# Conv module in two overlapped stages, and every weight load straight from the input

**Profile.** One profiled execution on the slowest core, in us unless ns is written; L12 is line 12 of the kernel. 1 busy time (PEld: TensorE's weight loads), 2 busy tenths in 40 slices (PEclk: granted clock), 3 DMA queues, 4 the chain that ended last, 5 costly groups with the idle time before them and its releaser, 6 DMA issues.

```text
span 15342.4 us, 151073 instructions; the slowest of 8 cores (15027.5 to 15342.4 us)
## 1 busy us (share of the span) xinstructions
PE 10392.0 (68%) x55556; PEld 5608.8 (37%) x55556; DVE 4599.7 (30%) x8604; ACT 1442.9 (9%) x3156; POOL 1527.9 (10%) x1924
## 2 busy tenths in 40 slices
PE   5665556566665786656788879866679997633455
PEld 2332323333332343323344435433335443422343
DVE  1115555111121115564111221355621122254111
ACT  1100000100001110001000011000010001100100
POOL 0110000011110110100111101000001110100111
PEclk8887777888887888877877778767677777766766
DMA  8998888999998998866999979845569998945678
GB/s 141 146 145 117 123 130 135 124 155 151 155 149 157 188 191 156 157 126 131 175 181 175 179 182 218 202 118 144 134 140 214 197 198 213 326 140 182 225 233 269
DMA packets 2093670, 2616.35 MB, mean 171 GB/s; under 512 B 251600, under 2 KB 1904720, under 8 KB 1905360
## 3 DMA queue, kind: packets, MB, share of 16 engines
q0 software_dynamic: 1789952, 2013.39, 76.0%
q1 hardware_dynamic: 302992, 593.30, 10.9%
HBM read 3081.59 MB, written 541.00 MB: 236 GB/s over the span
## 4 chain that ended last, share of the span: by engine, by line
DMA 44%; PE 31%; DVE 16%; issue 4%; ACT 3%; DVEq 1%; SPq 0%; ACTq 0%; POOLq 0%; POOL 0%
PE ps L324 17%; DMA sb_wb<-w_in_o 12%; DVE sb_RG L607 12%; PE ps L339 10%; DMA sb_wb<-w_in_e 9%; DMA wscr<-sb_wb 5%; DMA sb_wb<-wscr 4%; DMA sb_wb<-w_out_e 4%; DMA sb_wb<-w_out_o 3%; DMA sb_RG<-stpT 3%; DVE sb_RG L635 2%; PE ps L454 2%; DMA sb_wb<-pool_w 2%; PE ps L785 2%; DMA sb_RG<-stcT 1%
## 5 line engine op out<-in xcount | busy, mean ns | idle before, releaser
L324 PE MATMUL ps<-sb_hT,sb_wb 128*128 128x384 bf16 (+1 forms) x36864 | 6064.2, 334 | 1706.2 <-DMA sb_wb<-w_in_o 800.7
L324 PEld LDWEIGHTS ps<-sb_hT,sb_wb 128*128 128x128 bf16 x36864 | 3586.6, 108 | 4178.7 <-issue 2346.1
L339 PE MATMUL ps<-sb_wb,sb_yT 128*128 128x512 bf16 x10240 | 2603.4, 420 | 338.7 <-DMA sb_wb<-w_out_e 139.9
L607 DVE SCALAR_TENSOR_TENSOR sb_RG<-sb_RG,sb_cols 128x384 f32<-128x384 f32 x2880 | 1780.8, 618 | 307.8 <-DVE sb_RG L607 10.6
L339 PEld LDWEIGHTS ps<-sb_wb,sb_yT 128*128 128x128 bf16 x10240 | 1064.0, 105 | 1860.2 <-issue 1362.3
L344 DVE TENSOR_TENSOR sb_xres<-ps,sb_xres 128x512 f32<-128x512 f32 x1280 | 883.6, 691 | 1973.0 <-PE ps L339 1973.0
L298 POOL DMA_DIRECT2D sb_wb<-wscr x960 | 513.5, 535 | 5581.5 <-PE ps L324 3055.5
L646 PE MATMUL ps<-sb_RG,sb_ones_f 128*128 128x384 f32 (+1 forms) x256 | 152.0, 693 | 1347.5 <-ACT sb_RG L642 1121.8
L785 PE MATMUL ps<-sb_RG,sb_wb 128*128 128x384 bf16 (+1 forms) x4096 | 689.6, 337 | 310.0 <-DVE sb_RG L768 188.0
L794 DVE SCALAR_TENSOR_TENSOR sb_yT<-ps,sb_cols,sb_RG 128x384 bf16<-128x384 f32 (+1 forms) x256 | 141.1, 551 | 2495.2 <-ACT sb_RG L791 2474.5
L454 PE MATMUL ps<-sb_wb,sb_hT 128*128 128x512 bf16 x2560 | 654.9, 422 | 169.6 <-DMA sb_wb<-w_in_e 108.8
(11 more groups left out here) (101 smaller groups left out, 3150.8 us busy)
## 6 DMA issues: line engine op xcount, KB each, us to landing
sb_wb<-wscr POOLq DMA_DIRECT2D x960, 1024.0 KB, 9.1
wscr<-sb_wb SPq DMA_DIRECT2D x480, 1024.0 KB, 10.3
sb_wb<-w_in_e POOLq DMA_DIRECT2D x381, 1024.0 KB, 20.3
sb_wb<-w_in_o POOLq DMA_DIRECT2D x248, 1024.0 KB, 25.2
sb_wb<-w_out_e POOLq DMA_DIRECT2D x130, 1024.0 KB, 16.7
sb_wb<-w_out_o POOLq DMA_DIRECT2D x129, 1024.0 KB, 18.6
sb_wb<-pool_w POOLq DMA_DIRECT2D x72, 1024.0 KB, 23.0
sb_xres<-xin SPq DMA_DIRECT2D x10, 2048.0 KB, 18.4
```

Of the source, the lines that this page charges most:

```text
L324: e.matmul(out, lhsT=lhsT, rhs=rhs, start=st, stop=sp),
L339: e.matmul(out, lhsT=lhsT, rhs=rhs, start=st, stop=sp),
L607: tr.op("dve", lambda e, cacc=cacc, ext=ext, wk=wk, k=k: e.scalar_tensor_tensor(out=cacc, in0=ext[:, k:k + T], scalar=wk, in1=cacc, op0=AL ...
```

**Old kernel.**

- time, median of 2 runs: 15536.17 us (15427.2 to 15645.15)
- profiled execution, time: 15343.7 us
- its span, slowest core: 15342.4 us (all cores 15027.5 to 15342.4)
- busy: TensorE, its weight loads, VectorE, ScalarE, GpSimd: 68%, 37%, 30%, 9%, 10%
- queue of the weight loads (q0), share of 16 DMA engines: 76.0%
- HBM read, written: 3081.59 MB, 541.00 MB
- loads from scratch, issue to landing, median: 9.1 us
- loads from `w_in_e`, `w_in_o`, `w_out_e`: 20.3, 25.2, 16.7 us
- stores to scratch: 10.3 us

**Computes.**

```python
def _even_layer(x, conv_prefix, g_in, w_in, ..., w_out):
    h = _rmsnorm(x, g_in)
    z = h @ w_in.astype(x.dtype)                      # 4096 x 24576
    u, v, gate_a, glu_a, glu_b, gate_b = jnp.split(z, ..., axis=-1)
    ...
    glu = glu_a * jax.nn.sigmoid(glu_b)
    ext = jnp.concatenate([conv_prefix.astype(glu.dtype), glu], axis=1)
    c = _causal_dwconv(ext, conv_w, conv_b)           # 31 taps
    c = _layernorm(c.reshape(n, L, B_HEADS, B_HD), ...).reshape(n, L, B_W)   # 8 heads of 512
    y_b = jax.nn.silu(c) * jax.nn.silu(gate_b)
    y = jnp.concatenate([y_a, y_b], axis=-1) @ w_out.astype(x.dtype)
    return x + y, v, ext[:, -(CONV_W - 1):]
```

**Patch.** The scratch and the stores to it are gone: `wload` always reads the float32 input. The conv module is split into `stage1` (glu projections and taps) and `stage2` (statistics, gate projection, normalisation). For the prompt blocks `stage1` of head n + 1 is put ahead of `stage2` of head n, with the results of the taps in two sets of buffers; the sample block keeps the old order. The buffer `cvs` now lies on the second set, and the region `RG` grows from 7232 to 8192 elements. The bodies of the two stages are otherwise those of before.

```diff
--- before.py
+++ after.py
@@ -191,13 +191,6 @@
     convs_old = dout("convs_old", [NQ, (NPRE - DS) * D])
     pools_old = dout("pools_old", [NQ, (PPRE - DS) * 2 * D])
 
-    NW_ALLOC = 15 * D * D // (128 * 4096) + 64
-    WSC = 160
-    wscr_l = [nc.dram_tensor(f"wscr{i}", [WSC * 128, 4096], BF16).ap() for i in range((NW_ALLOC + WSC - 1) // WSC)]
-
-    def wscr_rows(n):
-        return wscr_l[n // WSC][(n % WSC) * 128:(n % WSC + 1) * 128, :]
-
...
-        RGN = 7232
+        RGN = 8192
...
-        cbuf = [rg(TMAX) for _ in range(HT)]
+        cbuf = [[rg(TMAX) for _ in range(HT)] for _ in range(2)]
...
-        cvs = rg(NQ * (NPRE + DS))
+        cvs = cbuf[1][0]
+        assert NQ * (NPRE + DS) <= HT * TMAX
...
-        wn = [0]
-        cur_blk = [0]
-        NPB = (NPT + 1 + BLK - 1) // BLK
 
         def wload(src_ap, nk, width):
             s = wb_i[0] % NWB
             wb_i[0] += 1
-            n = wn[0]
-            wn[0] += 1
-            b = cur_blk[0]
-            cb_ = n % NPB
-            nel = nk * width
-            if cb_ < b:
-                srcb = wscr_rows(n)[:, 0:nel]
-                dstb = wblk[s][:, 0:nel]
-                tr.dma("pool", lambda e, dstb=dstb, srcb=srcb: e.dma_start(out=dstb, in_=srcb),
-                       f"wb{s}", reads=[("ws", n)], writes=[("wb", s)])
-            else:
-                dst = wblk[s][:, 0:nel].rearrange("p (k c) -> p k c", k=nk)
-                src = src_ap.rearrange("(k p) c -> p k c", p=128)
-                tr.dma("pool", lambda e, dst=dst, src=src: e.dma_start(out=dst, in_=src),
-                       f"wb{s}", writes=[("wb", s)])
-                if cb_ == b:
-                    srcs = wblk[s][:, 0:nel]
-                    dsts = wscr_rows(n)[:, 0:nel]
-                    tr.dma("sp", lambda e, dsts=dsts, srcs=srcs: e.dma_start(out=dsts, in_=srcs),
-                           f"wst{s}", reads=[("wb", s)], writes=[("ws", n)])
+            dst = wblk[s][:, 0:nk * width].rearrange("p (k c) -> p k c", k=nk)
+            src = src_ap.rearrange("(k p) c -> p k c", p=128)
+            tr.dma("pool", lambda e, dst=dst, src=src: e.dma_start(out=dst, in_=src),
+                   f"wb{s}", writes=[("wb", s)])
             return s
...
-            for g in range(KD // 8):
-                bufi = ygi[0] % 2
-                ygi[0] += 1
-                for hd in range(8 // HT):
-                    j_h0 = g * 8 + hd * HT
-                    for pr in range(HT // 2):
-                        j0 = j_h0 + 2 * pr
-                        ba = inproj_fm(w_in_e, 3 * D + j0 * 128, T)
...
-                    b1, b2 = psalloc(2)
-                    for q in range(HT):
-                        cq = fm(cbuf[q], T)
...
-                    for pr in range(HT // 2):
-                        j0 = j_h0 + 2 * pr
-                        bgb = inproj_fm(w_in_e, 5 * D + j0 * 128, T)
...
-                flush_outproj(w_out_e)
-                pend.append((KD // 8 + g, bufi))
+            def stage1(g, hd, par):
+                j_h0 = g * 8 + hd * HT
+                for pr in range(HT // 2):
+                    j0 = j_h0 + 2 * pr
+                    ba = inproj_fm(w_in_e, 3 * D + j0 * 128, T)
+                    bb = inproj_fm(w_in_e, 4 * D + j0 * 128, T)
...
+                        cacc = fm(cbuf[par][2 * pr + fi], T)
...
+            def stage2(g, hd, par):
+                j_h0 = g * 8 + hd * HT
+                if hd == 0:
+                    bufi_g[g] = ygi[0] % 2
+                    ygi[0] += 1
+                bufi = bufi_g[g]
+                b1, b2 = psalloc(2)
+                for q in range(HT):
+                    cq = fm(cbuf[par][q], T)
+                    sq = fm(sqb[q % 2], T)
+                    tr.op("act", lambda e, cq=cq, sq=sq: e.activation(out=sq, in_=cq, func=AF.Square),
+                          reads=[("cb", par, q)], writes=[("sq", q % 2)])
+                    tr.op("pe", lambda e, cq=cq, q=q, b1=b1: e.matmul(ps[b1][:, 0:T], lhsT=ones_f[:, :], rhs=cq, start=(q == 0), stop=(q == HT - 1)),
+                          reads=[("cb", par, q), "ones_f"], writes=[("ps", b1)], sig=(q == HT - 1))
+                    tr.op("pe", lambda e, sq=sq, q=q, b2=b2: e.matmul(ps[b2][:, 0:T], lhsT=ones_f[:, :], rhs=sq, start=(q == 0), stop=(q == HT - 1)),
+                          reads=[("sq", q % 2), "ones_f"], writes=[("ps", b2)], sig=True)
...
+                for pr in range(HT // 2):
+                    j0 = j_h0 + 2 * pr
+                    bgb = inproj_fm(w_in_e, 5 * D + j0 * 128, T)
...
+                        cq = fm(cbuf[par][q], T)
...
+                if hd == 8 // HT - 1:
+                    flush_outproj(w_out_e)
+                    pend.append((KD // 8 + g, bufi))
+
+            bufi_g = {}
+            heads = [(g, hd) for g in range(KD // 8) for hd in range(8 // HT)]
+            if is_s:
+                for (g, hd) in heads:
+                    stage1(g, hd, 0)
+                    stage2(g, hd, 0)
+            else:
+                for idx, (g, hd) in enumerate(heads):
+                    stage1(g, hd, idx % 2)
+                    if idx >= 1:
+                        stage2(heads[idx - 1][0], heads[idx - 1][1], (idx - 1) % 2)
+                stage2(heads[-1][0], heads[-1][1], (len(heads) - 1) % 2)
             flush_outproj(w_out_e)
 
             if last_p:
```

More of the change, by code:

```diff
@@ L423, in build_program @@
         for bi, (bty, btiles) in enumerate(blocks):
-            cur_blk[0] = bi
-            wn[0] = 0
             nt = len(btiles)
@@ L565, in build_program @@
             tr.alias(["lnrstd"], ["vbf", "RG"])
-            P3K = [("cb", q) for q in range(HT)] + [("cn", 0), ("cn", 1), ("sgb", 0), ("sgb", 1), ("sig", 0), ("sig", 1),
+            P3K = [("cb", p_, q) for p_ in range(2) for q in range(HT)] + [("cn", 0), ("cn", 1), ("sgb", 0), ("sgb", 1), ("sig", 0), ("sig", 1),
                                                      ("cvb", 0), ("cvb", 1), ("sq", 0), ("sq", 1), "mean", "msq", "cvs", "p3"]
@@ L573, in fm @@
                 return RG[:, a:a + n]
-            for g in range(KD // 8):
-                bufi = ygi[0] % 2
-                ygi[0] += 1
-                for hd in range(8 // HT):
-                    j_h0 = g * 8 + hd * HT
-                    for pr in range(HT // 2):
-                        j0 = j_h0 + 2 * pr
-                        ba = inproj_fm(w_in_e, 3 * D + j0 * 128, T)
[L583 to L634, removed]
-                                        tr.op("dve", lambda e, c3=c3, ext3=ext3, wk=wk, k=k: e.scalar_tensor_tensor(
-                                            out=c3, in0=ext3[:, :, k:k + DS], scalar=wk, in1=c3, op0=ALU.mult, op1=ALU.add),
-                                              reads=["cvs", "cols", ("cb", 2 * pr + fi)], writes=[("cb", 2 * pr + fi)])
-                    b1, b2 = psalloc(2)
-                    for q in range(HT):
-                        cq = fm(cbuf[q], T)
-                        sq = fm(sqb[q % 2], T)
-                        tr.op("act", lambda e, cq=cq, sq=sq: e.activation(out=sq, in_=cq, func=AF.Square),
-                              reads=[("cb", q)], writes=[("sq", q % 2)])
-                        tr.op("pe", lambda e, cq=cq, q=q, b1=b1: e.matmul(ps[b1][:, 0:T], lhsT=ones_f[:, :], rhs=cq, start=(q == 0), stop=(q == HT - 1)),
-                              reads=[("cb", q), "ones_f"], writes=[("ps", b1)], sig=(q == HT - 1))
-                        tr.op("pe", lambda e, sq=sq, q=q, b2=b2: e.matmul(ps[b2][:, 0:T], lhsT=ones_f[:, :], rhs=sq, start=(q == 0), stop=(q == HT - 1)),
-                              reads=[("sq", q % 2), "ones_f"], writes=[("ps", b2)], sig=True)
-                    mean = fm(meanb, T)
-                    rstd = fm(rstdb, T)
-                    msq = fm(msqb, T)
-                    nfe = float(HT * 128)
-                    tr.op("dve", lambda e, mean=mean, b1=b1: e.tensor_scalar(out=mean, in0=ps[b1][:, 0:T], scalar1=1.0 / nfe, scalar2=None, op0=ALU.mult),
-                          reads=[("ps", b1)], writes=["mean"])
-                    tr.op("dve", lambda e, mean=mean, msq=msq: e.tensor_tensor(out=msq, in0=mean, in1=mean, op=ALU.mult),
-                          reads=["mean"], writes=["msq"])
-                    tr.op("dve", lambda e, rstd=rstd, msq=msq, b2=b2: e.scalar_tensor_tensor(out=rstd, in0=ps[b2][:, 0:T], scalar=1.0 / nfe, in1=msq,
-                                                                                        op0=ALU.mult, op1=ALU.subtract),
-                          reads=[("ps", b2), "msq"], writes=["lnrstd"])
-                    tr.op("dve", lambda e, rstd=rstd: e.tensor_scalar(out=rstd, in0=rstd, scalar1=LN_EPS, scalar2=None, op0=ALU.add),
-                          reads=["lnrstd"], writes=["lnrstd"])
-                    tr.op("act", lambda e, rstd=rstd: e.activation(out=rstd, in_=rstd, func=AF.Sqrt),
-                          reads=["lnrstd"], writes=["lnrstd"])
```

(126 more changed lines are left out.)

**Forecast.** Weight loads, and VectorE in the conv module, were taken to bound the kernel. Terms -440 + 260 + 380 + 1900 = +2100 us on a profiled 15342 us gave 17450 us, range 16700 to 18100 us.

**After the run.** New time over old: 1.0967, so slower.

The changed kernel took 16904.3 us (median of 12 runs, 16686.13 to 17297.61) against 15463.05 us for the kernel before (median of 10). It is slower: the ratio is 1.0967, with a 95% interval of 1.0868 to 1.1067, taken from the runs in which neither die lagged behind the other at a lower clock. The profiled execution spans 16818.4 us on its slowest core, 1476 us more than before.

The account below looks back on a forecast made before the run.

Parts of the forecast that it names:

- the last block's loads: Last block, not pipelined: with all 480 loads direct in place of from scratch, it goes from 2398.5 us to about 4300 us.
- The price of a direct load: Weight loads straight from float32 inputs: one every 8.4 us without stores, against 9.2 us now; about 4030 us a block.
- the two queues' summed share: DMA engines, 3072 to 4608 us: direct loads took 102.3%, stores 9.6% more; together 1.12, which divides 9.4 us to 8.4.
- The pauses: First three blocks: an estimated 350 us each for norms and starts, when full weight buffers pause loads; 4380 us each.
- the first block gain 440 us: First block, with all loads direct and no stores: from 4821.9 to 4380 us.
- the next two lose 260 and 380 us: Second and third blocks, with all loads direct: from 4118.1 and 4003.5 us to 4380 us each.
- TensorE's waits for statistics: Conv module: pipelining removes waits of 1121.8 + 380.7 us, most of it swallowed since loads come no faster than 8.4 us.

**Why the prediction was right in its sum, and where its terms were off.**

**The direction and the cause.** The prediction was 17450 us, slower, mostly because the last block's loads turn from cheap to dear. Shown: that block went from 2399 to 4200 us (4300 was forecast), 1801 us more where the whole kernel lost 1476, and this is the main cause of the outcome. With the scratch kept and the conv module overlapped, the last block took 2396 us and the kernel 15125 us against 15399 us before; with direct loads in the old order the kernel took 17413 us. Each load of the last block reads 2.1 MB of float32 in short rows where it read 1.05 MB of bf16 in long ones, and the DMA engines are full (share 1.04, before 0.69) while TensorE is busy 1581 us of 4200. The Trainium skill, "HBM Reference", section "Specifications (TRN2)", gives about 358 GB/s for a core when both cores of a pair stream. The traces agree: where both cores of a pair loaded with full engines, a core read 333 to 345 GB/s in three forms of load, and beside a quiet neighbour 395 to 427 GB/s.

**The price of a direct load.** The prediction had one every 8.4 us once the stores are gone, by scaling the shares. The changed kernel landed 201.87 MB between 2600 and 4100 us, 192.5 loads, one in 7.8 us (7.9 and 8.0 in the like stretches of the next two blocks). This term was mis-sized: I held the two queues' summed share at 1.12, and without stores the share of the load queue alone rose to 115.5% and each load took less of it. 0.6 us on 480 loads is 290 us a block. The pauses were estimated at 350 us a block; with 480 x 7.8 = 3740 us of transfers they are 410 to 510 us, which gives part of that back. So the two errors have opposite signs, and that the last block came near its 4300 us is in part luck. The first three blocks took 4249, 4154 and 4216 us where 4380 was forecast, and the kernel 16904 us, not 17450.

**What bytes and rows each cost.** The prediction took the direct load's price as one number. Two runs split it. Direct loads with rows of 16 KB (weights permuted) came every 6.1 us; bf16 loads from scratch cut into rows of 512 B and 1 KB gave a last block of 2625 us against 2396 us with 8 KB rows. So in the last block the doubled read is the larger part, 1406 to 1575 us, and short rows 229 to 398 us. Over the whole kernel the rows weigh more: with rows of 16 KB and every load still direct, the first three blocks took 3506 to 3547 us in place of 4154 to 4249, and the kernel 14802 us, under the 15399 us of the kernel before. The Trainium skill, "DMA: Bandwidth & Descriptors", section "Why small descriptors are slow (HBM only)", names a fixed cost of about 3 cycles a packet as one of two reasons why small descriptors are slow. The direction agrees: short rows cost time in both forms. The packet count alone does not explain it: bf16 loads with rows of 1 KB and of 512 B both made 272 packets, and read 333 and 290 GB/s. The cast always came with the doubled read here; that bytes and not the cast set the price is inferred from the like read rates, beside a loading neighbour (336 and 345 GB/s) and a quiet one (395 and 427), and not shown by a run of its own.

**The scratch in the first three blocks.** The prediction had the first block gain 440 us from the stores' end and the next two lose 260 and 380 us. Measured: -621, +11 and +285 us on the slowest cores, -643, -106 and +360 us by means of the eight cores. The loss of the second block did not come. These figures hold the overlap too. With direct loads in the old order the means of all four blocks changed by -459, +44, +501 and +1985 us, together 2071 us, where the forecast's terms make 2100. Compared with the kernel that keeps the scratch and the overlap, the three blocks took 12619 against 12683 us, so there the 480 stores cost about what the cheap loads save. The scratch earns its keep in the last block alone.

**The overlap.** The prediction said that the overlap removes TensorE's waits for statistics, 1121.8 + 380.7 us, and that the loads swallow most of it. Neither half held as it stood. The wait for the convolution's taps went, the wait for their squares, which ScalarE computes for the variance, did not: 1077 us in the changed kernel, and 1019 us where loads were as before, so it was not the loads that swallowed the gain. ScalarE reaches the squares only after copies that wait behind VectorE's taps of the next head. The overlap alone gained 273 us. With those copies moved to VectorE, the wait in the third block fell from 329 to 88 us, and 156 us of wait came back at the PSUM banks that VectorE frees; the kernel took 14935 us against 15125, with runs that overlap, so the rest of the 1500 us is not got by that either. Beside direct loads the overlap did not gain less: without it the kernel took 17413 us, with it 16904, and the first three blocks 12846 and 12371 us by means of the eight cores. How large that gain is isn't settled by these runs, as the last block, which the overlap does not touch, differs by 123 us too. The forecast let the overlap gain almost nothing, and its 17450 us lies near the 17413 us of the kernel that has no overlap.

**What to carry to other kernels.**

When a cache of converted data is judged, price it stage by stage: here the write-once, read-often scratch broke even over three blocks and paid 1800 us in the fourth, which has the same loads and half the matmul time. Before overlapping two stages, follow each in-order engine through the new order and ask what the first instruction of the late stage stands behind: here copies of 30 columns on ScalarE held 637 of 1019 us of wait (382 us were left with the copies on VectorE). Then ask what holds the engine next: in one block 156 of the 241 us so removed came back elsewhere. Price a load that casts float32 to bf16 by the bytes that it reads, and look at its rows before the loads are called the limit: longer rows alone took the changed kernel from 16904 to 14802 us.

**What the runs showed of the hardware.**

Counted by bytes read, loads reached much the same rate while both cores of a pair loaded: 336 GB/s for bf16 rows of 8 KB, 333 for bf16 rows of 1 KB, and 345 for cast float32 rows of 16 KB. Below it stayed bf16 rows of 512 B, at 290 GB/s, and cast loads with short rows, at 269 GB/s over 1500 us (201.87 MB landed) and 293 in the v projection of the last block, where loads alone set the pace.

A core's rate depends on its neighbour (the pairs are cores 0 and 1, 2 and 3, and so on). In the last block of the kernel before, from 14250 to 14300 us, cores 0, 2 and 7 moved 396, 398 and 400 GB/s while cores 1, 3 and 6 moved 83, 155 and 73. With cast loads of 16 KB rows a core read 427 GB/s while its neighbour moved 14, and with cast loads in short rows it landed 8.91 MB in 50 us, 356 GB/s read, while its neighbour landed 1.58 MB. Loads of 512 B rows stayed at 290 GB/s although the neighbour moved only 152.

The packet count does not follow the rows alike in the two kinds: a bf16 load cut into rows of 1 KB made 7775 / 28.6 = 272 packets of about 4 KB, one cut into rows of 512 B 3392 / 12.45 = 272 as well, and a cast load that lands rows of 1 KB made 26933 / 25.1 = 1073, about one a row.

Small transfers felt the full engines. The waits for the sample block's state loads rose from 454.9 to 769.4 us for the pool state and from 124.5 to 226.5 us for the conv state, while their median time to landing rose only from 5.1 to 6.1 us and from 3.9 to 5.8 us.
